# The odd columns of two projections in one weight slab each instead of two

**Profile.** One profiled execution on the slowest core, in us unless ns is written; L12 is line 12 of the kernel. 1 busy time (PEld: TensorE's weight loads), 2 busy tenths in 40 slices (PEclk: granted clock), 3 DMA queues, 4 the chain that ended last, 5 costly groups with the idle time before them and its releaser, 6 DMA issues.

```text
span 3046.4 us, 41145 instructions
## 1 busy us (share of the span) xinstructions
PE 2914.3 (96%) x15600; PEld 2294.8 (75%) x15600; DVE 1268.8 (42%) x2023; ACT 1147.1 (38%) x1676; POOL 1509.7 (50%) x1883
## 2 busy tenths in 40 slices
PE   7999989899999999999999999999999988999998
PEld 6776668688888876767888887757777676888886
DVE  4066664552211746052362225151466633462222
ACT  4534623542222426244332225253554424442222
POOL 5445511456555665537565564514326315665653
PEclk9999999999999999999999999989999899999999
DMA  4322100333323323225322222312212104422222
GB/s 139 104 84 90 60 19 3 132 93 97 98 94 97 134 96 104 104 71 199 124 91 97 97 96 91 117 44 84 73 55 94 49 26 148 162 97 95 92 97 83
DMA packets 80673, 284.16 MB, mean 93 GB/s; under 512 B 8968, under 2 KB 9096, under 8 KB 79744
## 3 DMA queue, kind: packets, MB, share of 16 engines
q1 hardware_dynamic: 66240, 236.36, 23.2%
q10 hardware_dynamic: 13296, 41.97, 3.7%
q0 software_dynamic: 976, 3.56, 0.4%
HBM read 260.86 MB, written 20.99 MB: 93 GB/s over the span
## 4 chain that ended last, share of the span: by engine, by line
PE 47%; POOL 23%; issue 22%; DVE 4%; ACT 3%; DMA 0%; POOLq 0%; ACTq 0%; SPq 0%; DVEq 0%
POOL slab_r L3055 23%; PE bank L377 12%; PE bank L379 12%; PE bank L378 12%; PE bank L626 2%; PE bank L603 1%; PE bank L510 1%; PE bank L697 1%; PE bank L1080 1%; PE bank L1004 1%; PE bank L745 1%; PE bank L520 1%; PE bank L1109 0%; PE bank L808 0%; PE bank L684 0%
## 5 line engine op out<-in xcount | busy, mean ns | idle before, releaser
L3055 POOL TENSOR_TENSOR slab_r<-slab,slab_high 128x256 fp32r<-128x256 f32 x1768 | 1409.1, 829 | 1322.1 <-ACT slab_high L1254 1315.1
L377 PE MATMUL bank<-xh,slab_high 128*128 128x512 f32 x2256 | 906.4, 402 | 11.9 <-POOL slab_r L3055 11.6
L379 PE MATMUL bank<-xh,slab_r 128*128 128x512 f32 x2256 | 881.9, 391 | 0.0
L378 PE MATMUL bank<-x_raw_r,slab_high 128*128 128x512 f32 x2064 | 807.3, 391 | 0.0
L1254 ACT CAST slab_high<-slab 128x1024 fp32r<-128x1024 f32 x442 | 462.4, 1046 | 444.4 <-DMA slab<-in_w_down 216.6
L378 PE MATMUL bank<-work_r,slab_high 128*128 128x512 f32 x1376 | 543.3, 395 | 0.0
L377 PEld LDWEIGHTS bank<-xh,slab_high 128*128 128x128 f32 x2256 | 426.0, 189 | 130.9 <-issue 27.9
L379 PEld LDWEIGHTS bank<-xh,slab_r 128*128 128x128 f32 x2256 | 425.5, 189 | 92.2
L377 PE MATMUL bank<-work_r,slab_high 128*128 128x512 f32 x1184 | 470.6, 397 | 21.5 <-DMA cst<-in_cst 14.9
L379 PE MATMUL bank<-work_r,slab_r 128*128 128x512 f32 x1184 | 472.0, 399 | 0.0
L378 PEld LDWEIGHTS bank<-x_raw_r,slab_high 128*128 128x128 f32 x2064 | 390.1, 189 | 80.8 <-issue 3.9
(11 more groups left out here) (459 smaller groups left out, 2766.2 us busy)
## 6 DMA issues: line engine op xcount, KB each, us to landing
slab<-in_w_down SPq DMA_DIRECT2D x88, 512.0 KB, 3.5
slab<-in_w_up SPq DMA_DIRECT2D x64, 512.0 KB, 3.4
slab<-in_w_gates SPq DMA_DIRECT2D x56, 512.0 KB, 3.5
slab<-in_w_merge SPq DMA_DIRECT2D x48, 512.0 KB, 4.0
slab<-in_w_gu SPq DMA_DIRECT2D x44, 512.0 KB, 3.5
slab<-in_w_in_a SPq DMA_DIRECT2D x32, 512.0 KB, 3.6
gates<-staging ACTq DMA_DIRECT2D x56, 256.0 KB, 2.1
slab<-in_w_out SPq DMA_DIRECT2D x24, 512.0 KB, 3.5
```

The lines of the kernel that those rows point to most:

```text
L377: first = pe.matmul(bank[b][:, :], wh, mh, start=start, stop=False)
L378: pe.matmul(bank[b][:, :], wh, ml, start=False, stop=False)
L379: end = pe.matmul(bank[b][:, :], wl, mh, start=False, stop=stop)
L3055: low = pool.tensor_tensor(slab_low[:, slot, at], slab[:, slot, at], plain(slab_high[:, slot, at]), ALU.subtract)
```

**Starting point.**

| what | value |
|---|---|
| median of three runs | 3047.11 us (3044.61 to 3052.28) |
| the profiled execution, its span | 3046.4 us |
| PE busy | 2914.3 us (96%) |
| POOL busy | 1509.7 us (50%) |
| DVE busy | 1268.8 us (42%) |
| ACT busy | 1147.1 us (38%) |
| bytes moved by DMA | 284.16 MB, mean 93 GB/s |

**Reference program.**

```python
# first block: widths 512,512,512,512,64,8 and 512,512,512,64,64,160
xn = _rms_norm(h, mix_norm[l])
proj = xn @ w_in[l]
attn_cols, rwkv_cols, gate_cols = _split(proj, (ATTN_IN, RWKV_IN, GATE_IN))
q, k, v, q_idx, k_idx, w_idx = _split(attn_cols, ATTN_SPLITS)
...
head_scores = jax.nn.relu(jnp.einsum('bqhd,bsd->bqhs', qib, k_idx32) * IDX_DIM ** -0.5)
scores = jnp.einsum('bqhs,bqh->bqs', head_scores, wib) * IDX_HEADS ** -0.5
...
# third block: mi, mf, dbeta, da are 4 columns wide each, llr is 16
(mq, mk, mv, mo, mi, mf, lq, lk, lv, lr, llr, dq, dk, dv, dz, dbeta, da, gates) = jnp.split(proj, idx, axis=-1)
li = mi.astype(f32) + b_if[:N_HEADS]
lf = jax.nn.log_sigmoid(mf.astype(f32) + b_if[N_HEADS:])
...
lg = jax.nn.log_sigmoid(llr.astype(f32) @ w_gla_lr.astype(f32) + b_gla.astype(f32)) / GLA_TAU
g_dec = -jnp.exp(a_log.astype(f32)) * jax.nn.softplus(da.astype(f32) + dt_bias.astype(f32))
beta = jax.nn.sigmoid(dbeta.astype(f32))
```

**Patch.** In the first block the 64 index-key columns, which had a slab of their own in which they stood twice, move to columns 64 to 127 of the slab that holds the last 32 low-rank columns and the 8 index weights. ScalarE copies bank rows 64 to 127 twice, into both halves of tile 30, and then evicts the whole bank into tile 31. In the third block the two narrow slabs become one: rows 96 to 99 hold `mf`, rows 100 to 103 `dbeta`. ScalarE copies rows 96 to 99 to the head of tile 17 and rows 96 to 103 to rows 64 to 71 of tile 17, and then evicts the bank into tile 16. The sigmoid of `dbeta` and the matmul that spreads its rows work on 8 rows instead of 4. The wait for the store of `x` comes at the sixth of the tiles after the first four, not at the seventh. The two slabs less are taken out of the stream that SyncE, ScalarE and GpSimd follow.

```diff
-        stream = [("w_in_a", 0, 32, DC), ...
+        A_TILES = list(range(16)) + [31] + list(range(16, 30))
+        IN_A, IN_M, INDEX_KEYS, MIXED = len(A_TILES), 17, 30, 31
+        stream = [("w_in_a", 0, IN_A, DC), ...
-        stream += [("w_in_m", 0, 18, DC), ...
+        stream += [("w_in_m", 0, IN_M, DC), ...
-        A_TILES = list(range(16)) + [30, 31] + list(range(16, 30))
-        A_ALONE, A_SUMS, A_FLIPS, A_VALUES, A_SCORES = 8, range(9, 13), range(13, 17), (15, 16), range(18, 30)
+        A_ALONE, A_SUMS, A_FLIPS, A_VALUES, A_SCORES = 8, range(9, 13), range(13, 17), (15, 16), range(17, 29)
...
-            dense("in_m", 18 - RING, DC, xnk, ["act"], xn_split)
+            dense("in_m", IN_M - RING, DC, xnk, ["act"], xn_split)
...
-                for b, row in ((7, W(ROW)), (6, W(17))):
+                for b, row, r in ((7, W(ROW), slice(32, 36)), (6, W(17), slice(HD, HD + 8))):
...
-                    pe.matmul(bank[b][:, :], sel[32:36, :], row[32:36, :], start=True, stop=True)\
+                    pe.matmul(bank[b][:, :], sel[r, :], row[r, :], start=True, stop=True)\
...
-            for p in range(A_ALONE, 32):
+            for p in range(A_ALONE, IN_A):
                 high_turn()
                 act.wait_ge(psum_for["act"], n.next(psum_for["act"]))
+                if A_TILES[p] == MIXED:
+                    for r in (slice(0, HD), slice(HD, P)):
+                        act.copy(W(INDEX_KEYS)[r, :], bank[p % RING][HD:P, :])
                 act.copy(W(A_TILES[p]), bank[p % RING][:, :]).then_inc(evac, n.up(evac))
...
-            for t in range(18 - RING):
+            for t in range(IN_M - RING):
                 high_turn()
-                if t == 6:
+                if t == 5:
                     act.wait_ge(S("x_stored"), 32)
                 act.wait_ge(psum_for["act"], m0 + t + 1)
-                act.copy(W(12 + t if t < 6 else t - 6), bank[t % RING][:, :]).then_inc(evac, 1)
+                if t == 4:
+                    act.copy(W(17)[0:4, :], bank[t % RING][96:100, :])
+                    act.copy(W(17)[HD:HD + 8, :], bank[t % RING][96:104, :])
+                act.copy(W(12 + t if t < 5 else t - 5), bank[t % RING][:, :]).then_inc(evac, 1)
...
-                act.activation(W(17)[32:36, :], W(17)[32:36, :], ACT.Sigmoid)\
+                act.activation(W(17)[HD:HD + 8, :], W(17)[HD:HD + 8, :], ACT.Sigmoid)\
...
-    tiles += [_odd(w, [(0, 2048, 64), (64, 2048, 64)]), _odd(w, [(0, rk + 14 * P, 32), (32, 2112, 8)])]
-    A["w_in_a"] = _slabs(tiles[:16] + tiles[30:] + tiles[16:30], 1)
+    mixed = _odd(w, [(0, rk + 14 * P, 32), (32, 2112, 8), (64, 2048, 64)])
+    A["w_in_a"] = _slabs(tiles[:16] + [mixed] + tiles[16:30], 1)
...
-    odd = [_odd(w, [(0, 4 * W_, 4), (32, d0 + 4 * W_ + 4, 4), (64, l0 + 4 * W_, 16)]),
-           _odd(w, [(0, 4 * W_ + 4, 4), (32, d0 + 4 * W_, 4)])]
+    odd = [_odd(w, [(0, 4 * W_, 4), (32, d0 + 4 * W_ + 4, 4), (64, l0 + 4 * W_, 16), (96, 4 * W_ + 4, 4),
+                    (100, d0 + 4 * W_, 4)])]
```

More of the change, by code:

```diff
@@ L115, in constants @@
     sel = np.zeros((P, 4, P))
-    for base in (0, 32):
+    for base in (0, 32, HD + 4):
         for h in range(4):
@@ L245, in program @@
         AHEAD_M, AHEAD_L, IN_GDN, FIRST_D = 16, 16, (16, 16), 12
-        stream = [("w_in_a", 0, 32, DC), ("w_gates1", 0, 16, DC), ("w_merge1", 0, 8, 0), ("w_out1", 0, DC, DC)]
+        A_TILES = list(range(16)) + [31] + list(range(16, 30))
+        IN_A, IN_M, INDEX_KEYS, MIXED = len(A_TILES), 17, 30, 31
+        stream = [("w_in_a", 0, IN_A, DC), ("w_gates1", 0, 16, DC), ("w_merge1", 0, 8, 0), ("w_out1", 0, DC, DC)]
         stream += feed_forward("w_gu", 2, "w_down1", PARTS1)
@@ L251, in program @@
         stream += feed_forward("w_up2", 1, "w_down2", PARTS2)
-        stream += [("w_in_m", 0, 18, DC), ("w_gates3", 0, EARLY_M, DC), ("w_in_l", 0, 16, DC),
+        stream += [("w_in_m", 0, IN_M, DC), ("w_gates3", 0, EARLY_M, DC), ("w_in_l", 0, 16, DC),
                    ("w_gates3", EARLY_M, EARLY_L, DC), ("w_in_d", 0, FIRST_D, DC),
@@ L699, in logits @@
                     .then_inc(psum_for["dve"], hand(4 + g % 2, "dve"))
-            for p in range(A_ALONE, 32):
-                if p == 31:
+            for p in range(A_ALONE, IN_A):
+                if p == IN_A - 1:
                     mark("attention")
@@ L726, in _ @@
                     if p == A_SCORES[0]:
-                        pe.wait_ge(*last[A_TILES.index(31) % RING])
+                        pe.wait_ge(*last[A_TILES.index(MIXED) % RING])
                         turn([(W(31)[:, t * P:(t + 1) * P], t * P) for t in range(NT)], 4, "dve")
@@ L1865, in _ @@
             m0 = tiles("in_m")
-            for t in range(18 - RING):
+            for t in range(IN_M - RING):
                 high_turn()
-                if t == 6:
+                if t == 5:
                     act.wait_ge(S("x_stored"), 32)
                 act.wait_ge(psum_for["act"], m0 + t + 1)
-                act.copy(W(12 + t if t < 6 else t - 6), bank[t % RING][:, :]).then_inc(evac, 1)
-            n.seen[psum_for["act"].name] = m0 + 18 - RING
-            n.made[evac.name] = m0 + 18 - RING
+                if t == 4:
+                    act.copy(W(17)[0:4, :], bank[t % RING][96:100, :])
+                    act.copy(W(17)[HD:HD + 8, :], bank[t % RING][96:104, :])
+                act.copy(W(12 + t if t < 5 else t - 5), bank[t % RING][:, :]).then_inc(evac, 1)
+            n.seen[psum_for["act"].name] = m0 + IN_M - RING
+            n.made[evac.name] = m0 + IN_M - RING
             act.wait_ge(evac, n.own(evac))
@@ L3089, in _ @@
             pool.dma_start(cst[:, 4 * P:NCST], a["cst"][:, 4 * P:NCST]).then_inc(S("const_ready"), 16)
-            low_parts(LOOK + 32 - RING)
+            low_parts(LOOK + IN_A - RING)
             pool.wait_ge(S("const_ready"), 16)
@@ L3169, in _ @@
             low_parts(16 - EARLY_2 + 24 + DC + FFN2 + DC * len(PARTS2))
-            low_parts(18 + EARLY_M)
+            low_parts(IN_M + EARLY_M)
             pool.wait_ge(S("h_ready"), n.next(S("h_ready"), 4))
```

**Predicted.** TensorE was taken to bound the kernel where the change acts. Two slabs saved at 5.44 us each, with copies and store wait off the path, gave 3047.1 - 2 x 5.44 = 3036.2 us, between 3031.5 and 3041.5.

**Outcome.** The edit hardly moved the run time (-0.38%).

The kernel with the change took 3036.72 us (median of five runs, 3035.54 to 3037.26), the kernel before beside it 3050.91 us (3044.61 to 3052.28). The ratio is 0.9962 with a 95% interval of 0.9949 to 0.9975: 0.25% to 0.51% less; the two medians by themselves stand at 0.9953. The profiled execution took 3035.99 us, its span is 3034.2 us against 3046.4 us.

What follows compares the result with a forecast made beforehand.

Steps and rivals of the forecast that it cites:

- A slab is worth 5.44 us, the interval between bare evictions: Narrow slabs of the first and third blocks: removing one saves 5.44 us in each, the interval at which bare slabs follow.
- ScalarE's four extra copies fit into its idle time: Four added 512-column copies, 0.58 us each, 2.3 us in all, fit into 3.8 us idle before the next eviction.
- The store of x, awaited one tile earlier, is early enough or covered: Third block: store issued at 1911.31 must land by 1937.77, 26 us later; idle time and banks cover some microseconds' lateness.
- What follows moves ahead as a whole: Attention and the first mixer's gate rows start from the end of the narrow slabs and move ahead, keeping both 5.44 us gains.
- three other banks as cover: During ScalarE's added copies, TensorE has three other banks to go on with, so none of the 2.3 us is on the path.
- The time: Whole kernel: 3036.2 us, 0.36% less; faster by over 0.3% with chance 0.68, within 0.3% 0.28, slower 0.04.

**Why the prediction came out right, and the step that missed.**

The main cause: in both projections TensorE alone sets the pace, so a slab padded with empty columns costs its 24 matmuls of 512 columns and nothing else. Taking the slab away shortened the stretch around it, from the norm ahead of the projection to the first work on its narrow columns, by 5.45 us in the first block and by 5.45 us in the third; multiplying one slab of each block a second time, with the loads, splits and evictions still gone, brought both stretches back to their old 112.58 and 83.44 us and the kernel to 3046.28 us against 3047.13.

- *A slab is worth 5.44 us, the interval between bare evictions.* Right: 5.45 and 5.45 us in the change's trace, 5.44 and 5.44 in a second one, 5.39 and 5.42 with the first or the third block changed alone. An interval of evictions is the measure to take: the records' 0.39 us for one matmul overlap, and 24 of them would be 9.4 us. The matmuls start every 0.227 us (5.44 / 24). The Trainium skill ("TensorE: Matmul & The Clock Gate", Wait — 56ns, not 53.3ns?) has 215.7 ns from start to start at 512 columns and full clock, which would make an estimate of 5.2 us for a slab; the trace shows 5% more at a granted clock of 1.00, and the measurement decides.
- *ScalarE's four extra copies fit into its idle time.* Right: they took 0.58 to 0.59 us each, and its idle time before the next eviction fell from 3.84 to 3.40 us in the first block and from 3.91 to 2.78 us in the third, with TensorE still the releaser. No matmul waited for them.
- *The store of x, awaited one tile earlier, is early enough or covered.* Right: the store landed 6.3 us after its issue, and the eviction that needs it came 26.5 us after the issue, released by TensorE.
- *What follows moves ahead as a whole.* This step missed, by a small amount. It holds for the first block, behind which the next stretch took 1761.81 us before and 1762.32 and 1761.68 us in two traces of the change. Behind the third, the stretch in which the gate rows are made grew from 13.83 to 14.88 us. The projection's loop deals its tiles to four PSUM banks in turn, and one tile less turns that deal: the last tile now stands in the bank that the first gate slab is written to, and TensorE waits 0.77 us for ScalarE to evict it. With the third block changed alone the stretch took 14.64 us, with the first block changed alone 13.85. No run moved the gate slab to another bank; the wait is read from the trace and the code. The forecast named three other banks as cover for the evictions in the loop, and did not follow the deal of banks across the loop's end. So where a gain of 10.9 us was forecast, the traces give 9.85.
- *The time.* 3036.2 us was forecast and 3036.72 measured, but that closeness owes something to chance: the kernel before stood at 3047.11 us when the forecast was made, at 3050.91 with two runs more and at 3047.13 in 28 runs, so the measured gain was 14.2 us between the medians in one comparison and 8.4 us in the other. By the ratio, a gain of over 0.3% was measured in the first (0.38%, interval 0.25% to 0.51%) and not in the second (0.28%, interval 0.18% to 0.38%).

**What to carry to other kernels.**

Where one engine's matmuls set the pace, price a tile by the interval between evictions of bare tiles around it, and count padding as full work: a slab with 8 useful columns costs what one with 128 does, while the copies that share one out cost nothing here, where the evicting engine's idle time of 3.8 to 3.9 us was longer than the 1.2 us that they take. When a loop over a ring of banks or buffers gets one turn shorter or longer, follow which bank the next stage begins with. When the gain is of the size of the scatter from run to run, cut both traces at the same instructions and compare stretch by stretch; stretches that the change does not touch show how much of a difference is scatter.

**What the runs showed of the hardware that was not expected.**

One kernel's time on one chip moves by 11 us (3040.27 to 3051.26 us, 28 runs), as much as the whole change gives, and goes with the mean granted clock (0.977 to 0.983); which of the two drives the other is not shown. The largest movement in the traces sits where TensorE has gaps. In the stretch from the last mixer's last chunks to the third feed-forward, 2502 to 2640 us of the kernel before, TensorE is busy 88% of the time: it took 137.83 us at a granted clock of 0.95, and in two executions of the changed kernel, with the same matmuls there, 134.44 us at 0.96 and 138.30 us at 0.95. The last feed-forward, with TensorE busy 99% and a clock of 1.00, took 398.07 us before and 398.08 and 397.99 us in those two. ScalarE's copy out of a bank takes 0.58 us for 4 rows of 512 elements and 0.58 to 0.59 us for 128.
